# Diagonal 32x32 blocks of the chunk inverse by forward substitution on VectorE, beside the local attention, with two doubling levels left in the recurrence

## What was changed

The 32x32 diagonal blocks of all 24 matrices (6 heads, 4 chunks) are inverted in `window_region`. PE forms the 96 blocks of key products during unit 0, ACT copies them to SBUF, and two DMAs' worth of transfers through DRAM lay the blocks out with one block on each of 96 partitions. POOL builds the decays and signs, and DVE does 30 substitution steps of two operations, five steps after each of the units 3 to 8. The result goes through DRAM again and is laid into the layout of the recurrence. There the first level becomes one masked broadcast of these blocks, and two levels are left of six. The order of the region is rewritten in seven slots per chunk; the preparation moves to banks 1 and 4. The working tiles lie in the eight weight-split buffers, so that four splits move from the region before to the end of the recurrence.

```diff
+EDGE, EDGE_LEVELS = 32, 5
+LATE = LEVELS - EDGE_LEVELS
...
+def solve_step(nc, dve, SOL, TMP, rows, j, product, step):
+    X = SOL[rows, :].rearrange("p (s t) -> p s t", t=EDGE)
+    w = EDGE - 1 - j
+    both = [rows.stop - rows.start, j, w]
+    part = TMP[rows, 0:j * w].rearrange("p (s t) -> p s t", t=w)
+    dve.wait_ge(step, j)
+    nc.vector.tensor_tensor(part, X[:, 0:j, j:j + 1].broadcast_to(both), X[:, j:j + 1, j + 1:].broadcast_to(both),
+                            ALU.mult).then_inc(product, 1)
+    dve.wait_ge(product, j)
+    nc.vector.tensor_tensor(X[:, 0:j, j + 1:], X[:, 0:j, j + 1:], part, ALU.add).then_inc(step, 1)
...  window_region, SyncE
+            for dst, src in inner["flat"]:
+                sp.dma_start(dst, src).then_inc(R["flat"], 16)
+            sp.wait_ge(R["flat"], 16 * 2)
+            for i, (flat, _) in enumerate(inner["flat"]):
+                for b in range(B):
+                    sp.dma_start(SMALL[M * b:M * b + M, EDGE * i:EDGE * i + EDGE],
+                                 bass.AP(flat.tensor, EDGE * b, [[P, M], [1, EDGE]])).then_inc(R["edge_gates"], 16)
+            sp.wait_ge(R["keys_copied"], 2)
+            for b in range(B):
+                sp.dma_start(inner["keys_flat"][b].rearrange("m s t -> s m t"),
+                             KC[EDGE * b:EDGE * b + EDGE, :].rearrange("s (m t) -> s m t", t=EDGE)).then_inc(
+                    R["keys_out"], 16)
+            sp.wait_ge(R["keys_out"], 16 * B)
+            sp.dma_start(KB[rows, :], inner["keys_flat"].rearrange("b m s t -> (b m) (s t)")).then_inc(R["keys_in"], 16)
+            sp.wait_ge(R["solved"], 1)
+            sp.dma_start(inner["solved_flat"].rearrange("b m s t -> (b m) (s t)"), SOL[rows, :]).then_inc(
+                R["solved_out"], 16)
+            sp.wait_ge(R["solved_out"], 16)
+            for b in range(B):
+                sp.dma_start(TC[EDGE * b:EDGE * b + EDGE, :].rearrange("s (m t) -> s m t", t=EDGE),
+                             inner["solved_flat"][b].rearrange("m s t -> s m t")).then_inc(inner["solved_in"], 16)
...  window_region, TensorE: after scores(0)
+            def key_edges():
+                for m in range(M):
+                    h, n = m // NT, m % NT
+                    for b in range(B):
+                        k = K[:, h, n * P + EDGE * b:n * P + EDGE * b + EDGE]
+                        last = nc.tensor.matmul(
+                            PS[4 + m // 16][EDGE * b:EDGE * b + EDGE, EDGE * (m % 16):EDGE * (m % 16) + EDGE], k, k,
+                            start=True, stop=True)
+                    if m in (15, M - 1):
+                        last.then_inc(R["keys"], 1)
...  window_region, ScalarE: two copies in unit 0 (wait keys), one exponential in unit 1 (waits gap)
...  window_region, VectorE, after inverse(u - 1)
+                if 3 <= u <= N:
+                    for j in range(1 + 5 * (u - 3), 6 + 5 * (u - 3)):
+                        solve_step(nc, dve, SOL, TMP, rows, j, R["product"], R["step"])
...  window_region, GpSimd: sum of the masks, gate differences, signs, SOL = KB * DEC, ones on the diagonal
...  recurrence_region, VectorE
-                nc.vector.tensor_tensor(TT[n % 2][:, a:b, :], MT[n % 2][:, a:b, :],
-                                        mask[:, 0:1, :].broadcast_to([P, b - a, P]), ALU.mult).then_inc(R["tt_mask"], 1)
-                dve.wait_ge(R["tt_mask"], at(n, g))
-                nc.vector.tensor_tensor(TT[n % 2][:, a:b, :], TT[n % 2][:, a:b, :],
-                                        C["ident"][:, None, :].broadcast_to([P, b - a, P]), ALU.add).then_inc(R["tt0"], 1)
+                nc.vector.tensor_tensor(
+                    TT[n % 2][:, a:b, :].rearrange("p h (b t) -> p h b t", t=EDGE),
+                    edges[:, a:b, n, None, :].broadcast_to(shape),
+                    mask[:, 0:1, :].rearrange("p o (b t) -> p o b t", t=EDGE).broadcast_to(shape),
+                    ALU.mult).then_inc(R["tt0"], 1)
...  recurrence_region, TensorE: the order of a chunk
+                for slot in range(7):
+                    for g in range(G):
+                        if slot == 0:
+                            a(n, 0, g)
+                        if slot == 1:
+                            b(n, 0, g)
+                        if slot == 2:
+                            turn_inverse(n, g)
+                        if slot == 3:
+                            a(n, 1, g)
+                        if slot == 4:
+                            b(n, 1, g)
+                        if before >= 0:
+                            if slot == 0:
+                                s1(before, g)
+                            if slot == 1:
+                                s2(before, g)
+                            if slot == 2:
+                                s3(before, g)
+                            if slot == 3:
+                                s4(before, g)
+                            if slot == 5:
+                                head_sums(before, g)
+                        if after < NT:
+                            (p1, p2, p3, p4, p5, p6, p7)[slot](after, g)
+                        elif slot == 6:
+                            s1(n, g)
...  recurrence_region: weights of the next projection, loads on SyncE, splits on ScalarE and GpSimd
+                    if after == NT and slot >= 3:
+                        W.split_high(act, W.end("swa_v") + slot - 2)
...
+            pool.wait_ge(R["tt0"], at(NT - 1, G - 1))
+            W.split_low(pool, W.end("swa_v") + SPLIT, nc.gpsimd)
...  residual_region: no splits ahead of the end of swa_v
-                W.split_high(act, W.ahead("swa_v", gr))
+                W.split_high(act, min(W.ahead("swa_v", gr), W.end("swa_v")))
```

More of the change, by code:

```diff
@@ L143, in __init__ @@
         self.raw = [mem(f"w_raw{i}", P, CHUNK) for i in range(RAW)]
-        self.high = [mem(f"w_high{i}", P, CHUNK, dtype=F32R) for i in range(SPLIT)]
-        self.low = [mem(f"w_low{i}", P, CHUNK, dtype=F32R) for i in range(SPLIT)]
+        parts = Arena(nc)
+        mem("w_parts", P, 2 * SPLIT * CHUNK)
+        self.high, self.low = ([parts.at(f"w_{n}{i}", 4 * (SPLIT * j + i), P, CHUNK, dtype=F32R) for i in range(SPLIT)]
+                               for j, n in enumerate(("high", "low")))
+        self.plain = lambda name, i, w: parts.at(name, 4 * i, P, w)
         self.landed = [nc.alloc_semaphore(f"w_landed{i}") for i in range(RAW)]
@@ L1450, in window_region, with edges @@
     N, PARTS = 2 * SWA_DIL, 6
+    K, level_mask, H = inner["K"], inner["level_mask"], GDN_HEADS
+    M, B = H * NT, P // EDGE
+    KC, KB, DEC, TC, SOL, TMP, SMALL = (inner[n] for n in ("KC", "KB", "DEC", "TC", "SOL", "TMP", "SMALL"))
+    rows = slice(0, B * M)
+    gam, beta = SMALL[rows, 0:EDGE], SMALL[rows, EDGE:2 * EDGE]
+    square = [B * M, EDGE, EDGE]
+    def edges(t):
+        return t[rows, :].rearrange("p (s t) -> p s t", t=EDGE)
     def unit(u):
@@ L1548, in _ @@
                     exponentials(u)
+                if u == 0:
+                    for i in range(2):
+                        w = slice(16 * EDGE * i, min(16 * EDGE * (i + 1), M * EDGE))
+                        act.wait_ge(R["keys"], i + 1)
+                        nc.scalar.activation(KC[:, w], PS[4 + i][:, 0:w.stop - w.start], ACT.Copy).then_inc(
+                            R["keys_copied"], 1)
+                if u == 1:
+                    act.wait_ge(R["gap"], 2)
+                    nc.scalar.activation(DEC[rows, :], DEC[rows, :], ACT.Exp).then_inc(R["edge_decay"], 1)
                 if u >= 2 and (u - 2) % SWA_DIL == SWA_DIL - 1:
@@ L1604, in _ @@
                     inverse(u - 1)
+                if 3 <= u <= N:
+                    for j in range(1 + 5 * (u - 3), 6 + 5 * (u - 3)):
+                        solve_step(nc, dve, SOL, TMP, rows, j, R["product"], R["step"])
             dve.wait_ge(R["rows"], N)
+        @block.gpsimd
+        def _(pool):
+            pool.wait_ge(loaded, 16 * 2)
+            cover = level_mask[:, 0, :]
+            for i, part in enumerate([level_mask[:, i, :] for i in range(1, EDGE_LEVELS)] + [C["ident"][:]]):
+                if i:
+                    pool.wait_ge(R["covered"], i)
+                nc.gpsimd.tensor_tensor(cover, cover, part, ALU.add).then_inc(R["covered"], 1)
+            pool.wait_ge(R["edge_gates"], 16 * 2 * B)
+            nc.gpsimd.tensor_tensor(edges(DEC), gam[:, None, :].broadcast_to(square), gam[:, :, None].broadcast_to(square),
+                                    ALU.subtract).then_inc(R["gap"], 1)
+            nc.gpsimd.tensor_scalar(beta, beta, -1.0, None, ALU.mult).then_inc(R["signed"], 1)
+            pool.wait_ge(R["gap"], 1)
+            nc.gpsimd.tensor_scalar(DEC[rows, :], DEC[rows, :], 0.0, None, ALU.min).then_inc(R["gap"], 1)
+            pool.wait_ge(R["signed"], 1)
+            pool.wait_ge(R["edge_decay"], 1)
+            nc.gpsimd.tensor_tensor(edges(DEC), edges(DEC), beta[:, None, :].broadcast_to(square), ALU.mult).then_inc(
```

(123 more changed lines are left out.)

213 lines of the change are left out of this document (104 added, 109 removed).

## The program it belongs to

```python
decay = jnp.exp(jnp.where(incl, gam[..., :, None] - gam[..., None, :], -jnp.inf))
kk = jnp.einsum('bhnid,bhnjd->bhnij', kc, kc)
lower = jnp.eye(c) + jnp.where(strict, bc[..., :, None] * kk * decay, 0.0)
rhs = jnp.concatenate([vc * bc[..., None], kc * (bc * jnp.exp(gam))[..., None]], axis=-1)
sol = lax.linalg.triangular_solve(lower, rhs, left_side=True, lower=True, unit_diagonal=True)
...
def step(state, inp):
    u_n, w_n, qk_n, qd_n, kd_n, gl_n = inp
    delta = u_n - jnp.einsum('bhck,bhkv->bhcv', w_n, state)
    o_n = jnp.einsum('bhck,bhkv->bhcv', qd_n, state) + jnp.einsum('bhij,bhjv->bhiv', qk_n, delta)
    state = gl_n[..., None, None] * state + jnp.einsum('bhck,bhcv->bhkv', kd_n, delta)
```

## Where the time went without the edit

| what | value |
|---|---|
| median of 3 runs | 2867.46 us (2866.38 to 2867.61) |
| profiled execution: span in the trace (no other time of it is on record) | 2866.3 us |
| PE busy over the span | 93% |
| DVE, ACT, POOL busy over the span | 52%, 38%, 15% |
| local attention, stretch 1486 to 1545 us | PE busy 53.99, DVE 25.40, ACT 24.96, POOL 0.00 us |
| recurrence: its first preparation, 1545 to 1564 us | PE busy 14.11 us, granted clock 0.53 |
| recurrence: POOL's masks for the levels | 48 of about 1.0 us, starts from 1558.0 to 1706.4 us |

### Its profile

One profiled execution on the slowest core, in us unless ns is written; L12 is line 12 of the kernel. 1 busy time (PEld: TensorE's weight loads), 2 busy tenths in 40 slices (PEclk: granted clock), 3 DMA queues, 4 the chain that ended last, 5 costly groups with the idle time before them and its releaser, 6 DMA issues. The chain is left out here.

```text
span 2866.3 us, 32688 instructions
## 1 busy us (share of the span) xinstructions
PE 2653.8 (93%) x12838; PEld 2117.6 (74%) x12838; DVE 1494.4 (52%) x2141; ACT 1085.4 (38%) x1659; POOL 438.2 (15%) x356
## 2 busy tenths in 40 slices
PE   8998998799999999969988998999998988899997
PEld 5676887577778888746777886887776865687775
DVE  5644553454456653365434545677634345676743
ACT  5653443533432322334323454322224446422223
POOL 4544442000000000000001433000020031200002
PEclk9998899999999999989998999999999999999999
DMA  6233002333023323222220001222332310122231
GB/s 216 92 107 118 1 1 84 112 103 103 23 88 103 96 90 94 74 74 74 81 88 1 1 1 52 81 88 91 108 95 93 96 45 30 57 90 89 88 109 61
DMA packets 82624, 222.06 MB, mean 77 GB/s; under 512 B 13293, under 2 KB 29949, under 8 KB 81283
## 3 DMA queue, kind: packets, MB, share of 16 engines
q1 hardware_dynamic: 78112, 205.49, 22.4%
q10 hardware_dynamic: 4360, 14.49, 1.4%
HBM read 213.60 MB, written 11.58 MB: 79 GB/s over the span
## 5 line engine op out<-in xcount | busy, mean ns | idle before, releaser
L230 DVE TENSOR_TENSOR w_low<-w_raw,w_high 128x1024 fp32r<-128x1024 f32 (+2 forms) x341 | 410.8, 1206 | 874.2 <-ACT w_high L220 874.0
L292 PE MATMUL bank<-x_high,w_high 128*128 128x512 f32 x1840 | 742.7, 404 | 32.2 <-DVE x_low L486 20.4
L293 PE MATMUL bank<-x_low,w_high 128*128 128x512 f32 x1840 | 734.5, 399 | 0.0
L294 PE MATMUL bank<-x_high,w_low 128*128 128x512 f32 x1840 | 731.2, 397 | 0.0
L220 ACT ACTIVATE w_high<-w_raw 128x1024 fp32r<-128x1024 f32 (+2 forms) x380 | 386.3, 1019 | 620.5 <-PE bank L294 502.4
L292 PEld LDWEIGHTS bank<-x_high,w_high 128*128 128x128 f32 x1840 | 349.0, 190 | 142.4 <-issue 53.0
L293 PEld LDWEIGHTS bank<-x_low,w_high 128*128 128x128 f32 x1840 | 349.0, 190 | 87.8 <-issue 5.5
L294 PEld LDWEIGHTS bank<-x_high,w_low 128*128 128x128 f32 x1840 | 348.6, 189 | 83.1
L294 PE MATMUL bank<-f_high,w_low 128*128 128x512 f32 x528 | 209.9, 397 | 0.0
L292 PE MATMUL bank<-f_high,w_high 128*128 128x512 f32 x528 | 208.8, 395 | 0.9 <-DVE w_low L230 0.9
L293 PE MATMUL bank<-f_low,w_high 128*128 128x512 f32 x528 | 208.4, 395 | 0.0
(11 more groups left out here) (605 smaller groups left out, 4090.2 us busy)
## 6 DMA issues: line engine op xcount, KB each, us to landing
w_raw<-in_ffn_in_dram SPq DMA_DIRECT2D x132, 512.0 KB, 3.3
w_raw<-in_ffn_out_dram SPq DMA_DIRECT2D x48, 512.0 KB, 3.5
w_raw<-in_gdn_in_dram SPq DMA_DIRECT2D x24, 512.0 KB, 3.3
w_raw<-in_mix_in_dram SPq DMA_DIRECT2D x22, 512.0 KB, 4.3
w_raw<-in_ffn_out_dram SPq DMA_DIRECT2D x24, 384.0 KB, 3.1
w_raw<-in_swa_qk_dram SPq DMA_DIRECT2D x12, 512.0 KB, 3.3
bias_rows<-bias_row ACTq DMA_DIRECT2D x4, 1280.0 KB, 13.8
w_raw<-in_mix_gate_a_dram SPq DMA_DIRECT2D x8, 512.0 KB, 3.3
```

What stands on the lines that cost most here:

```text
L230: (on or self.nc.vector).tensor_tensor(self.low[c % SPLIT][:, 0:w], self.raw[c % RAW][:, 0:w], self.high[c % SPLIT][:, 0:w].bitcast(F32), ...
L292: nc.tensor.matmul(out, wh, high[:, k, :], start=first + at == 0, stop=False)
L293: nc.tensor.matmul(out, wh, low[:, k, :], start=False, stop=False)
L294: last = nc.tensor.matmul(out, wl, high[:, k, :], start=False, stop=first + at == depth - 1)
```

## Timing with the edit

Run time went down by 1.5%.

The kernel takes 2825.8 us (median of 4 runs, 2822.4 to 2828.4) against 2867.49 us before: 41.7 us less. The ratio of the runs on record is 0.9847, 95% interval 0.9833 to 0.9861 (the two medians alone divide to 0.9855). The forecast was 20 us less, 2847 us, with a range of 2822 to 2872; the time lies inside the range, but the change moved over twice as far as forecast.

A forecast was written before the change was run, and what follows sets the result against it. PE was taken to bound the recurrence, while in the attention neither engine was full and the units formed a loop through PE, DVE and ACT. Sum: -50 + 2 + 12 + 12 + 4 = -20 us, so 2847 us, range 2822 to 2872.

The forecast's parts named there:

- the price of the attention: Local attention: added key products 12 us, VectorE operations 12 us, and 4 us of delay from the last DRAM trip.
- the key products: Attention, ahead of the second unit: 96 small products at 0.12 to 0.13 us, 12 us or more, nearly all exposed.
- the substitution steps: Attention: 60 small VectorE operations at 0.28 us, 17 us, little absorbed by the units' idle time, so plus 12 us.
- the last trip through DRAM: End of the attention: the last trip delays the next stage by some 4 us.
- the forecast sum: Recurrence: three chunks at 26 to 27 us and a last one without preparation save about 50 us; weight splits add 2.
- waits for the readers of the banks: Recurrence: seven preparation steps each wait for the same bank's reader, lifting a chunk from 22 to 26 to 27 us.
- The record's price: Recurrence: 0.122 us per PE record at full clock, so 120 removed records are 14.6 us a chunk.
- the moved weight splits: End of the recurrence: four weight splits move there, mostly hidden, plus 2 us.
- The forecast way to a slower end: Keys' trip holds VectorE at unit 3, attention grows 45 us, chunks stay 32 us: 2892 us; chance of slower 0.16.

## Review

### Why the prediction fell short

The main cause of the measured 41.7 us is that PE has less to do in the recurrence: 480 records fewer, 54.0 us of busy time. The recurrence shrank from 200.7 to 150.7 us. Put back alone, without any of the removed copies, sums and masks, the records lengthened the recurrence again to 195.9 us, 45.2 of the 50.1 us. The step of the prediction that failed is the price of the attention: it put 28 us on the work that moved there, 12 for the key products, 12 for the substitution steps and 4 for the last trip through DRAM, and the stage grew by 6.3 us.

- **The recurrence came out at the forecast sum, in part by luck.** The step was: PE bounds it, four levels are 120 of 296 records a chunk at 0.122 us, so a chunk of 37 us falls to 22 in PE's records and rises to 26 or 27 by waits for the readers of the banks; some 50 us in all, less 2 us for the moved weight splits. The record's price was right. But a full chunk before is 39.26 us with 311 records, and after it is 24.49 us: 14.8 us less, where 10 to 11 were forecast, and the waits did not come (PE idle for 0.78 us a chunk, 1.44 before). The sum of 50 doesn't follow from 10 to 11 a chunk either: three such chunks give 30 to 33 us, and the last one would have to give 17 to 20, more than the 14.6 us of its records. Measured were 14.8 us in each of the two full chunks, 10.2 ahead of them and 10.4 behind, 50.1 us in all with the splits, against 48. Most of it comes from the levels: with two levels in the old order the stretch took 158.9 us. The other 8.3 us come with the new order and its banks.
- **The key products were mis-sized, 12 us against 1.94 us.** The price of 0.12 to 0.13 us was taken from records of 64 and 128 columns into the whole height of a bank, for 96 products; the trace has two records a product, so at that price it would have been 23 us. The new records have 32 columns and four neighbours write the four quarters of 32 partitions. In a run in which neighbours wrote the same quarter they took 5.65 us, 29 ns a record; the four quarters made them nearly three times as short again (10 ns). Why already the 29 ns are a quarter of the old price is open. The columns alone don't show it, since the attention's records of 64 columns cost 0.12 us as well as those of 128; the new records also have narrower weights, 32 columns instead of 128. Besides, they run while PE would have waited for the first logits: the second unit's scores start 5.2 us after the first's, as before. The Trainium skill's page "TensorE: Matmul & The Clock Gate", Part 3, "Packing small matmuls — row/col tiling", says that matrix products in different tiles of the array run concurrently; these two runs, 1.94 against 5.65 us, agree.
- **The substitution steps were sized right and placed wrong.** Forecast: 17 us of VectorE work, 12 of them exposed, because VectorE's idle time "ends in waits for PE". Measured: 17.9 us of work, of which about 1.5 us shows in PE's timeline. The step that failed was the reading of the stage. The prediction called neither engine full there and gave VectorE's 25.4 of 59 us; in the same stretch PE is busy for 54.0 of 59. A unit of 6.2 us was back-to-back PE work in which VectorE worked for 3.2, so an engine that waits for PE has that wait to spend. It was spent in the end: from 1516.6 to 1541.9 us VectorE was busy for 24.1 of 25.3 us, and the 1.5 us are what no longer fitted.
- **The last trip through DRAM** was forecast at 4 us of delay, with no row behind it, and cost 2.8 us.
- **One wait was not seen.** ScalarE's exponential of the decays stands in its queue ahead of the copies that the units need, and waits 6.0 us there for a DMA trip and two GpSimd operations. PE stood idle for 1.25 us behind it, and its next products ran at a granted clock of 0.57 for 2.9 us more; the fifth unit started 3.75 us later than before. With the exponential one unit later this unit started as early as before, and the attention took 64.3 us instead of 68.3. That the idle time brought the slow clock on is not shown.

In sum, over the profiled executions: -50.1 us in the recurrence where -48 was forecast, +6.3 in the attention where +28 was, and -1.9 elsewhere, 45.7 us less; the changed kernel's execution was 3.4 us shorter than its median. The forecast way to a slower end, VectorE held at the fourth unit by the keys' trip and chunks of 32 us, did not come: the blocks were ready on GpSimd at 1506.9 us, and the first step started at 1510.7.

### What to carry to other kernels

When work moves into another stage, look first for the engine whose records stand back to back there: the stage's row by engines shows it, and what moved onto another engine here went into that engine's waits until these were used up. Take the length of a loop's pass from one event to the same event in the next pass, and not from a stretch of a round length. Before pricing small matrix products by larger ones, count the records a product has, and ask whether neighbours write different partitions. An operation for the side work that waits in an in-order queue holds the main work behind it once the wait is longer than that work's own slack (4.75 us here): put it where its input has long been ready.

### What the runs showed of the hardware

Products of 32 columns took 10 ns a record when neighbours wrote different 32-partition quarters of a bank, and 29 ns when they wrote the same (1.94 and 5.65 us for 192, granted clock 0.94 and 0.98); the first took 15 ns where the granted clock was 0.50 (2.79 us). The Trainium skill's page "TensorE: Matmul & The Clock Gate", section "Wait — 56ns, not 53.3ns?", gives a floor of about 25 ns from start to start however few the columns: the 29 ns lie above it, the 10 ns below, so it doesn't hold across quarters.

VectorE's operations on 96x240 float32 with a broadcast operand took 0.38 to 0.40 us and those on 96x30 0.17 to 0.21. The Trainium skill's page "VectorE: DVE Perf Modes", section "The TRN2 errata — SBUF-src ops pay a fixed extra latency per instruction", has (N+151)/0.96 ns for a float32 `tensor_tensor` add, checked there for N of 512 and 2048. For these two sizes that is an estimate of 0.41 and 0.19 us; the measured ones agree within some 10%.

The granted clock fell for spells inside the attention, to 0.5 to 0.8 over the spell, in different units from run to run. A spell followed when PE had stood idle for 1.25 us (changed kernel), 2.2 us (products put back) and 3.05 us (no steps), and the same 24 value products then took 4.5 to 5.4 us instead of 2.9. The idle time alone doesn't tell when: a spell also came behind 0.60 us (kernel before, at 1523 us), and none behind 1.66 us (changed kernel, at 1538 us).
